# Bias in bf16 parts, a streamed gather and a moved combine in a mixture-of-experts loop

### What does this kernel compute?

```python
logits = h @ w_router + b_router
top_v, top_i = lax.top_k(logits, 4)
top_w = jax.nn.softmax(top_v, axis=-1)
# for every expert e, over the tokens that chose it:
gu = xb @ w_e1[e] + b_e1[e]            # w_e1[e]: 1024 x 2048
g, u = jnp.split(gu, 2, axis=-1)
g = jnp.minimum(g, 7.0)
u = jnp.clip(u, -7.0, 7.0)
act = g * jax.nn.sigmoid(1.702 * g) * (u + 1.0)
out = act @ w_e2[e] + b_e2[e]          # w_e2[e]: 1024 x 1024
y[token] += out * wts
```

### Which lines change?

Three things change in the expert part. The E1 bias was one fp32 row per expert (a matmul over 32 rows); it is now held as three bf16 parts stacked in 96 rows, which are split once by ScalarE and VectorE ahead of the experts, and the bias matmuls are bf16 over 96 rows. The gather had slices of h2 stationary and `pick` moving (16 matmuls of 64 columns) and gave the transposed tokens directly; now `pick` is stationary and h2 streams (4 matmuls of 512 columns), ScalarE copies the rows out of PSUM, four transposes turn them, and VectorE copies the result to `hsel`. The combine moves from between the E1 chunks to behind the gather, and the scatter transposes go ahead of those of the activation.

```diff
-        b_e1 = z_lru[:, 0:2048]
-        hsel = v3(z_attn, 0, KT, BLOCK)
+        b_e1 = z_lru[0:3 * EXPERTS, 0:2048]
+        b_e1_parts = [z[0:3 * EXPERTS, 1024:1536].bitcast(BF16) for z in (z_t, z_c)]
+        h_rows = z_lru[:, 0:512]
+        hsel = v4(z_attn, 0, 4, 2, BLOCK)
...
-        bias_pick = z_t[0:EXPERTS, 256:256 + BLOCK]
+        bias_pick = z_t[0:3 * EXPERTS, 256:256 + BLOCK // 2].bitcast(BF16)
...
             def gather(count):
                 pe.wait_ge(picked, count)
-                for k in range(KT):
-                    for t in range(TT):
-                        mm = pe.matmul(ps[:, 7, k * BLOCK:(k + 1) * BLOCK], h2[:, t, k * P:(k + 1) * P], pick[:, t, :],
-                                       start=(t == 0), stop=(t == TT - 1))
+                for t in range(TT):
+                    for c in range(2):
+                        mm = pe.matmul(ps[64 * c:64 * (c + 1), 7, :], pick[:, t, :], h2[:, t, 512 * c:512 * (c + 1)],
+                                       start=(t == 0), stop=(t == TT - 1), tile_position=(0, 64 * c))
                 mm.then_inc(gathered, 1)
+
+            def turn_rows(count):
+                pe.wait_ge(rows_out, count)
+                for m in range(4):
+                    mm = pe.transpose(ps[:, 7, m * P:(m + 1) * P], h_rows[:, m * P:(m + 1) * P], ident[:, :])
+                mm.then_inc(turned, 1)
...
             gather(1)
+            turn_rows(1)
...
                             pe.matmul(ps[64 * c:64 * (c + 1), 4 + b, :], bias_pick[:, :],
-                                      b_e1[0:EXPERTS, b * D + 512 * c:b * D + 512 * (c + 1)], start=True, stop=False,
+                                      b_e1_parts[b][:, 512 * c:512 * (c + 1)], start=True, stop=False,
                                       tile_position=(0, 64 * c))
...
-                        if k == 1:
-                            pe.wait_ge(o_done, done + 1)
-                            combine()
 
                     gather(done + 2)
-
-                    pe.wait_ge(act_done, done + 1)
-                    for c in range(4):
-                        mm = pe.transpose(ps[:, 6 - c // 2, c % 2 * P:(c % 2 + 1) * P], g_u[:, c * P:(c + 1) * P], ident[:, :])
-                    mm.then_inc(act_t_ps, 1)
+                    pe.wait_ge(o_done, done + 1)
+                    combine()
+
+                    pe.wait_ge(g_done, done * 3 + 1)
                     for t in range(TT):
                         mm = pe.transpose(ps[:, 4, t * P:(t + 1) * P], scat[:, t].rearrange("p a s -> p (a s)"), ident[:, :])
                     mm.then_inc(act_t_ps, 1)
+                    pe.wait_ge(act_done, done + 1)
+                    for m in range(4):
+                        mm = pe.transpose(ps[:, 6 - m // 2, m % 2 * P:(m % 2 + 1) * P], g_u[:, m * P:(m + 1) * P], ident[:, :])
+                    mm.then_inc(act_t_ps, 1)
+                    turn_rows(done + 2)
...
+            for i, q in enumerate((1, 2, 2)):
+                own = slice(EXPERTS * q, EXPERTS * (q + 1))
+                dve.wait_ge(b1_cast, (1, 1, 3)[i])
+                for b in range(2):
+                    ins = dve.tensor_tensor(b_e1[own, b * D:(b + 1) * D], b_e1[own, b * D:(b + 1) * D],
+                                            b_e1_parts[b][own, :], ALU.subtract)
+                ins.then_inc(b1_sub, 1)
...
-                    dve.wait_ge(gathered, done + 2)
-                    dve.tensor_copy(hsel[:, :, :], ps[:, 7, :].rearrange("p (k s) -> p k s", k=KT)).then_inc(hsel_done, 1)
-                    dve.wait_ge(act_t_ps, done * 2 + 1)
+                    dve.wait_ge(act_t_ps, done * 2 + 2)
                     dve.tensor_copy(act_t[:, 0:2].rearrange("p a b c -> p (a b c)"), ps[:, 6, 0:T]).then_inc(act_t_d, 1)
+                    hsel_out(done + 2)
...
-            load(b_e1[0:EXPERTS, :], a["b_e1"][0], moe_loaded)
+            for q in range(3):
+                load(b_e1[EXPERTS * q:EXPERTS * (q + 1), :], a["b_e1"][0], b1_loaded)
...
+            def rows_from_ps(count):
+                act.wait_ge(gathered, count)
+                act.activation(h_rows, ps[:, 7, :], ACT.Copy).then_inc(rows_out, 1)
```

More of the change, by code:

```diff
@@ L126, in layer @@
         fold = sb("fold", [P, EXPERTS])
-        expert_hot = sb("expert_hot", [EXPERTS, EXPERTS + 1])
+        expert_hot = sb("expert_hot", [3 * EXPERTS, EXPERTS + 1])
         eps = sb("eps", [P, 1])
@@ L217, in layer @@
         x_loaded, rows_loaded, small_loaded, x_again = sem("x_loaded"), sem("rows_loaded"), sem("small_loaded"), sem("x_again")
-        late_loaded, moe_loaded, pad_set = sem("late_loaded"), sem("moe_loaded"), sem("pad_set")
+        late_loaded, moe_loaded, pad_set, b1_loaded = sem("late_loaded"), sem("moe_loaded"), sem("pad_set"), sem("b1_loaded")
         out_stored = sem("out_stored")
@@ L240, in layer @@
         mod_row_done, bc_ps, bc_done = sem("mod_row_done"), sem("bc_ps"), sem("bc_done")
-        bias_split = sem("bias_split")
+        bias_split, b1_cast, b1_sub = sem("bias_split"), sem("b1_cast"), sem("b1_sub")
         y_ps, zero_set = sem("y_ps"), sem("zero_set")
@@ L248, in layer @@
         route_t_ps, route_t_done = sem("route_t_ps"), sem("route_t_done")
-        picked, gathered, hsel_done = sem("picked"), sem("gathered"), sem("hsel_done")
+        picked, gathered, rows_out, turned, hsel_done = (sem(n) for n in ("picked", "gathered", "rows_out", "turned", "hsel_done"))
         g_done, sig_done, act_done = sem("g_done"), sem("sig_done"), sem("act_done")
@@ L628, in _ @@
             pe.wait_ge(rank_done, 1)
+            pe.wait_ge(b1_cast, 4)
             def experts(turn, q, p):
@@ L645, in experts @@
                             for c in range(2):
-                                mm = pe.matmul(ps[64 * c:64 * (c + 1), 4 + b, :], hsel[:, k, :],
+                                mm = pe.matmul(ps[64 * c:64 * (c + 1), 4 + b, :], hsel[:, k % 4, k // 4, :],
                                                w[:, b * D + 512 * c:b * D + 512 * (c + 1)], start=False, stop=(k == KT - 1),
@@ L707, in _ @@
                 dve.tensor_copy(fold[32 * q:32 * (q + 1), :], ident[32 * q:32 * (q + 1), 32 * q:32 * (q + 1)])
-            dve.tensor_copy(expert_hot[:, 0:EXPERTS], ident[0:EXPERTS, 0:EXPERTS])
-            step(dve.tensor_copy(expert_hot[:, EXPERTS:], ident[0:EXPERTS, 0:1]))
+            for q in range(3):
+                own = slice(EXPERTS * q, EXPERTS * (q + 1))
+                dve.tensor_copy(expert_hot[own, 0:EXPERTS], ident[own, own])
+                ins = dve.tensor_copy(expert_hot[own, EXPERTS:], ident[own, EXPERTS * q:EXPERTS * q + 1])
+            step(ins)
             dve.wait_ge(rows_t, 1)
@@ L1061, in pick_tokens @@
                     dve.tensor_scalar(pick[:, t, :], slot_no[:, 0, :], rank[:, t, e], None, ALU.is_equal)
-                dve.tensor_scalar(bias_pick[:, :], ones[0:EXPERTS, 0:BLOCK], expert_hot[:, e], None, ALU.mult).then_inc(picked, 1)
+                dve.tensor_scalar(bias_pick[:, :], ones_b[0:3 * EXPERTS, 0:BLOCK], expert_hot[:, e], None,
+                                  ALU.mult).then_inc(picked, 1)
             pick_tokens(slice(0, 1))
@@ L1079, in _, with hsel_out @@
             dve.tensor_tensor(more_i[:, :], passes_f[:, 1:2], passes_f[:, 3:4], ALU.add).then_inc(rank_done, 1)
-            dve.wait_ge(gathered, 1)
-            dve.tensor_copy(hsel[:, :, :], ps[:, 7, :].rearrange("p (k s) -> p k s", k=KT)).then_inc(hsel_done, 1)
+            def hsel_out(count):
+                dve.wait_ge(turned, count)
+                dve.tensor_copy(hsel.rearrange("p m c s -> p (m c s)"), ps[:, 7, :]).then_inc(hsel_done, 1)
+            hsel_out(1)
             def experts(turn, q, p):
@@ L1328, in _, with b1_part @@
                 load(b_e2[64 * c:64 * c + EXPERTS, :], a["b_e2"][0, :, 512 * c:512 * (c + 1)], moe_loaded)
+            act.wait_ge(b1_loaded, 16 * 3)
+            def b1_part(i, own):
+                if i:
+                    act.wait_ge(b1_sub, i)
+                for b in range(2):
+                    ins = act.activation(b_e1_parts[b][own, :], b_e1[own, b * D:(b + 1) * D], ACT.Copy)
+                ins.then_inc(b1_cast, 1)
+            b1_part(0, slice(0, 3 * EXPERTS))
             act.wait_ge(bc_ps, 1)
             act.activation(g1_bc, ps[:, 6:8, :].rearrange("p a b -> p (a b)"), ACT.Copy).then_inc(bc_done, 1)
+            b1_part(1, slice(EXPERTS, 2 * EXPERTS))
+            b1_part(2, slice(2 * EXPERTS, 3 * EXPERTS))
             act.wait_ge(bc_ps, 2)
             act.activation(sh2_bc, ps[:, 6:8, :].rearrange("p a b -> p (a b)"), ACT.Copy).then_inc(bc_done, 1)
+            b1_part(3, slice(2 * EXPERTS, 3 * EXPERTS))
             act.activation(stats[:, 12:13], eps[:, 0:1], ACT.Sqrt)
@@ L1363, in _ @@
             act.activation(g2_bc, ps[:, 6:8, :].rearrange("p a b -> p (a b)"), ACT.Copy).then_inc(bc_done, 1)
+            def rows_from_ps(count):
+                act.wait_ge(gathered, count)
```

(8 more changed lines are left out.)

### What did one profiled run look like?

How to read it: one execution, slowest core, us unless ns; L and a number is a source line. 1 busy time by engine, 2 the same in 40 slices (tenths; PEclk the granted TensorE clock), 3 DMA queues, 4 the chain that set the end, 5 groups by cost and what they waited for, 6 DMA issues and landing times.

```text
span 1257.0 us, 16212 instructions
## 1 busy us (share of the span) xinstructions
PE 1201.1 (96%) x6281; PEld 597.2 (48%) x6281; DVE 306.6 (24%) x772; ACT 152.1 (12%) x338; POOL 20.9 (2%) x33
## 2 busy tenths in 40 slices
PE   3999899989999999999999999999999999999996
PEld 0888788545444444444444444444444444444443
DVE  0545564061111111121111111121111111121113
ACT  2214751130000000000000000000100000000001
POOL 1012000000000000000000000000000000000000
PEclk9999999997999999999999999999999999999999
DMA  9995444985999999999999999999999999999990
GB/s 354 345 345 176 134 136 134 362 331 229 406 417 417 418 418 418 418 418 418 418 418 417 419 417 418 418 418 418 417 417 417 417 417 418 417 417 418 418 393 35
DMA packets 106322, 460.61 MB, mean 366 GB/s; under 512 B 8746, under 2 KB 33746, under 8 KB 72469
## 3 DMA queue, kind: packets, MB, share of 16 engines
q1 hardware_dynamic: 103328, 456.18, 91.0%
q10 hardware_dynamic: 2965, 4.05, 1.0%
HBM read 459.15 MB, written 1.05 MB: 366 GB/s over the span
## 4 chain that ended last, share of the span: by engine, by line
PE 91%; DVE 3%; ACT 2%; DMA 2%; issue 1%; SPq 0%; DVEq 0%
PE ps L646 36%; PE ps L671 18%; PE ps L601 10%; PE ps L417 10%; PE ps L609 5%; PE ps L636 5%; PE ps L536 2%; DMA ring<-in_w_ada 2%; PE ps L658 1%; ACT z_q L1371 1%; PE ps L505 1%; PE ps L415 1%; ACT z_p L1233 1%; PE ps L513 0%; PE ps L461 0%
## 5 line engine op out<-in xcount | busy, mean ns | idle before, releaser
L646 PE MATMUL ps<-ring,z_attn 128*64 128x512 f32 x2048 | 455.0, 597 | 0.0
L646 PEld LDWEIGHTS ps<-ring,z_attn 128*64 128x64 f32 x2048 | 141.7, 137 | 307.9 <-issue 307.9
L671 PE MATMUL ps<-ring,z_q 128*64 128x512 f32 x1024 | 226.8, 594 | 15.9 <-ACT z_q L1371 15.9
L417 PE MATMUL ps<-z_h,ring 128*128 128x256 f32 x672 | 149.1, 383 | 1.1 <-DVE z_h L731 1.1
L671 PEld LDWEIGHTS ps<-ring,z_q 128*64 128x64 f32 x1024 | 84.6, 137 | 137.5 <-issue 114.9
L417 PEld LDWEIGHTS ps<-z_h,ring 128*128 128x128 f32 x672 | 128.1, 192 | 20.0 <-DVE mod_a L726 1.3
L601 PEld LDWEIGHTS ps<-z_t,z_h 128*128 128x128 f32 x1056 | 123.7, 196 | 26.0 <-issue 26.0
L601 PE MATMUL ps<-z_t,z_h 128*128 128x64 f32 x1056 | 128.0, 281 | 0.0
L1098 DVE TENSOR_SCALAR z_attn<-ps 128x512 f32<-128x512 f32 x32 | 22.1, 691 | 412.2 <-PE ps L646 412.2
L1369 ACT ACTIVATE z_attn<-z_attn 128x512 f32<-128x512 f32 x32 | 20.2, 631 | 817.3 <-DVE z_attn L1098 817.3
L1111 DVE COPY z_q<-ps 128x512 f32<-128x512 f32 x32 | 22.1, 691 | 231.2 <-PE ps L671 231.2
(11 more groups left out here) (238 smaller groups left out, 555.6 us busy)
## 6 DMA issues: line engine op xcount, KB each, us to landing
ring<-in_w_e SPq DMA_DIRECT2D x384, 1024.0 KB, 14.4
ring<-in_w_ada SPq DMA_DIRECT2D x24, 1024.0 KB, 6.5
ring<-in_w_in SPq DMA_DIRECT2D x22, 1024.0 KB, 12.0
ring<-in_w_out SPq DMA_DIRECT2D x4, 1024.0 KB, 5.0
z_attn<-in_x ACTq DMA_DIRECT2D x1, 1024.0 KB, 5.2
z_gate<-in_x ACTq DMA_DIRECT2D x1, 1024.0 KB
out<-z_lru ACTq DMA_DIRECT2D x2, 512.0 KB, 2.7
ring<-in_w_rg SPq DMA_DIRECT2D x2, 256.0 KB, 8.8
```

The source lines that it names most:

```text
L417: mm = pe.matmul(dst, w[:, k, i * P:(i + 1) * P], h_t[:, k, :], start=(k == 0), stop=(k == KT - 1))
L646: mm = pe.matmul(ps[64 * c:64 * (c + 1), 4 + b, :], hsel[:, k, :], w[:, b * D + 512 * c:b * D + 512 * (c + 1)], start=False, stop=(k == KT ...
L671: mm = pe.matmul(ps[64 * c:64 * (c + 1), 6, :], act_t[:, k % 4, k // 4, :], w[:, (k % 2) * D + 512 * c:(k % 2) * D + 512 * (c + 1)], start ...
```

### How long did it take before?

| what | value |
|---|---|
| median time of 3 executions | 1249.39 us (1248.83 to 1250.38) |
| the profiled execution, its span | 1257.0 us |
| TensorE busy (PE) | 1201.1 us, 96% |
| weight loads of TensorE (PEld) | 597.2 us, 48% |
| VectorE / ScalarE busy | 306.6 us / 152.1 us |
| DMA over the span | 460.61 MB, mean 366 GB/s |
| E1 matmuls, line 646, busy | 455.0 us |
| E2 matmuls, line 671, busy | 226.8 us |
| gather matmuls, line 601, busy | 128.0 us |
| combine matmuls, line 609, busy | 65.6 us |
| bias matmuls of E1, line 636, busy | 63.6 us |
| 620.80 to 681.20 us: PE busy, DMA share, GB/s | 59.41 us, 1.02, 418 |
| start of two successive experts' bias matmuls | 649.43 and 679.21 us |
| first gather | starts at 282.02 us, lasts 6.93 us |
| first bias matmuls | start at 288.88 us, last 3.68 us |
| granted TensorE clock, 280 to 290 us | 0.59 |
| first transfer that waits for a used slot | issued at 296.08 us |

### What happened to the run time?

The kernel now needs 1.5% less time.

The change takes the kernel from 1249.89 us to 1234.0 us (medians of 4 executions each), a ratio of 0.985 with a 95% interval of 0.981 to 0.989. The forecast was 1228.4 us, with a range of 1221 to 1236. The profiled execution of before, 1257.0 us of span, is one of the longer ones of its kernel: a stretch of low clock at the first gather cost it about 6.5 us, so the difference of the two spans (24.5 us) overstates the change.

A forecast was written before the change was run, and what follows sets the result against it. TensorE looked like the bound before, with transfers slightly slower but hidden by the ring's lead; after, transfers set the end. From 1249.4 us, 17 at the tail and 4 at the start came off, giving 1228.4 us, range 1221 to 1236.

The forecast's parts named there:

- What bounds the kernel: Expert part: TensorE sets the end before, at 29.78 us per expert; after, the weights' transfers do, at 30.1 us.
- the ring's lead: Weight chunks landed ahead of TensorE: transfers end near 1223.7 us, the last second product at 1245.0; the change uses this up.
- TensorE's time per expert: Expert part: about 27.1 us per expert on TensorE after the change, from 29.78; most of the saving will not arrive.
- the new wait in front of E2: Before the second product, with the combine moved under VectorE's activation chain: the wait stays near 0.5 us.
- The term of the tail: End of the last expert: TensorE ends 4.3 us after the last landing instead of 21.3, saving 17 us.
- The term of the start: First expert: shorter gather and bias, less copies and transposes, start it and the ring's refill earlier, net 4 us.
- The sum: Whole kernel: 1249.4 us less 17 and 4 gives 1228.4 us, range 1221 to 1236.
- The bias splitting: Before the experts: it falls into idle VectorE and ScalarE time before 256 us.
- The way to a slower kernel: Expert part: waits for chunks lower the clock, 33.9 us per expert, about 1376 us; chance of slower 0.05.

The follow-up runs named there:

- E1: Not a run: each expert's first matrix product, which computes gu from weight chunks; E2 is the second product.
- light transfers: Each E1 chunk transferred only for its first 1024 of 2048 columns: kernel before 1250.45 us (ratio 0.999), changed kernel 1138.63 us.
- the second trace of each kernel: Kernel before and changed kernel, each run again with no edit: medians 1257.03 us (ratio 1.002) and 1232.31 us (ratio 0.984).

### Why was the prediction right, and which terms were off?

- **What bounds the kernel: right.** The forecast said that TensorE sets the end before, that the weights' transfers at 418 GB/s are already slightly slower, 30.1 us per expert against 29.78, and that the ring's lead hides it (the chunks that lie ready in SBUF before TensorE needs them). With a third of the experts' bytes left out the kernel before still took 1250.45 us (ratio 0.999), so the transfers did not set its end. With the same bytes left out of the changed kernel it took 1138.63 us, so there they do.
- **The main cause, and where the saving went.** The change made TensorE faster than the transfers, so that the end of the transfers now sets the time. In the expert part, from the start of the first E1 to the end of the last E2, TensorE needs 840.0 us in the changed kernel when the transfers are light (284.86 to 1124.9), and 951.1 before, likewise with light transfers (285.78 to 1236.9). The change thus took 111 us of work off TensorE. With all bytes the same stretch takes 934.0 us (286.21 to 1220.2): 94 of the 111 us came back as waits for chunks. The gain is mostly the lead, spent once. The last E2 used to end 21.4 us after the last transfer and now ends 5.7 us after it.
- **Each of three cuts below the transfers' pace gave this gain, once.** The bf16 bias alone gave 1234.73 us, the gather and combine alone 1234.85, both together 1234.0 and 1232.3 in two sets. Had the gain of 15.9 us followed each half's share of TensorE's saving, the bias alone would have stayed near 1243 us.
- **TensorE's time per expert: near.** Forecast 27.1 us, measured 26.26 with light transfers. The E1 bias takes 0.43 us until E1 starts instead of 0.5, E1 without the combine in its middle 13.7 instead of the 14.0 of the kernel before, and the new wait in front of E2 is 0.13 us instead of 0.5. None of it reaches the end, since both are under the transfers' 30.1.
- **The term of the tail was mis-sized: 17 us forecast, 15.6 measured (15.0 with the second trace of each kernel).** The forecast let the last E2 end 4.3 us after the last landing instead of 21.3. It ended 5.7 us after it, and 21.4 before. The forecast had taken 10.0 us from the landing of E1's last chunk to that of the last E2 chunk. In the trace TensorE starts on E1's last chunk at 1206.2 us and the transfers end at 1214.5, 8.3 us apart. A chunk is thus, by this reckoning, usable about 1.7 us after the point at which the bytes have it complete. The other parts of this term, 1.8 us for the last chunk and the gap of 5.2 (5.3 forecast) before E2's 7.1, came as forecast.
- **The term of the start was mis-sized: 4 us forecast, 2.7 measured (3.6 with the second trace of each kernel).** It took the first gather (6.93 us) and bias (3.68 us) at a low clock as the usual case, and took the result off a median whose executions were not of that kind. An execution of the kernel before (with light transfers) at full clock needed 5.48 us from the gather's start to E1, and the change needs 4.15: 1.3 us gained. The other 1.4 us come from the transfers: from the first one that waits for a used slot to the last landing they took 927.6 us before (296.08 to 1223.7) and 926.2 after (288.32 to 1214.5). In the first 34 us of this stretch, all at full clock, the old kernel freed slots too slowly to keep the queue busy, 373 GB/s on average against 393:

```profile
296.00:330.00 34.00, 33.50 (x170) 13.74 (x168) 6.54 (x17) 1.29 (x3) 0.00 (x0) 1.00 0.95 373
...
288.30:322.30 34.00, 33.87 (x164) 13.28 (x162) 6.63 (x17) 1.89 (x4) 0.00 (x0) 1.00 0.99 393
```

- **The sum.** Counted from the first gather to the end of the span, the kernel at full clock went from 968.5 (measured with light transfers, which leave the time of the kernel before as it is) to 950.4 us, 18.1 in all, against 21 forecast. The terms give 15.6 + 2.7, less 0.4 by which the part behind the last E2 is longer, so 17.9. Both terms were forecast too large, so no error covered another; the range was wide enough for them. The medians differ by 15.9; the rest lies ahead of the first gather, which started anywhere from 278.7 to 282.1 us in the eight traces of the study, with no order by kernel.
- **The bias splitting: free, as forecast.** The casts and subtractions ran from 233.7 to 249.1 us, and the first reading of the mixer's output by ScalarE stayed where it was, 256.32 us before and 256.35 after.
- **The way to a slower kernel did not come.** The forecast gave 1 in 20 to waits that pull the clock down. TensorE was busy 54.6 of 60.4 us, in stretches broken by waits of 0.55 us, at a granted clock of 1.00, the 2.4 GHz level. The Trainium skill, in "TensorE: Matmul & The Clock Gate", Part 1, says that the clock follows how busy the engine has been; this stretch agrees, with 90% busy at a clock of 1.00, but does not test it.

### What carries over to other kernels?

Before work is taken off an engine that is 96% busy, look at the queue that feeds it. Here a DMA share of 1.0 and a time to landing that grew from 10 to 19 us over the kernel meant that the feeder was already the slower side, and that three savings of different size returned little more than the lead that was left at the end. That lead can be read off in advance: it is the time from the last landing to the end of the last consumer, less the shortest such tail. To learn which side holds, halve some of the bytes and nothing else, once in each kernel.

### What was not expected of the hardware?

- **The rate of weights from HBM.** From 346 us on, when the refill of the ring was well under way, to the last chunks it held 416 to 419 GB/s in every slice, whether TensorE set the pace or waited, at a DMA share of 1.02. The Trainium skill, in "DMA: Bandwidth & Descriptors", "Where 436 GB/s comes from", puts the fabric's ceiling at 435 GB/s, and says in the same place that for transfers between HBM and SBUF a limit of about 358 binds, one core's half of 716 GB/s; here one core alone drew 418, so for a kernel on one core the measurement decides against the second figure, and it sits 4% under the first.
- **The queue did not hold 16 chunks.** When TensorE waits for chunks, a slot is freed 15 to 16 chunks (about 39 us) before its new content is needed, yet the time from issue to landing stayed at 22 to 23 us, about 9 chunks of 2.5 us. The rest of the time lies ahead of the issue, in the SyncE queue (the chain names SPq at 32%). It cost nothing, as the transfers ran without a gap. What limits it was not tested.
- **The same program meets a low clock in some executions.** The three traces that show it (the kernel before, twice, and gather and combine alone) have a mean granted clock of 0.57 to 0.68 at 280 to 290 us, a mixture of the 1.2 and 2.4 GHz levels; in both of the kernel before TensorE had been busy for 6.85 of the 10 us ahead of it. With light transfers the kernel before had 6.95 us of work in those 10 us, and the changed kernel in its first trace 6.85, at a clock of 1.00. So the busy time of those 10 us does not tell the two kinds apart. The low clock cost the kernel before 6.5 us from the first gather to the end: 975.0, against 968.5 with light transfers at full clock. By their times, 18 of its 40 executions were of this kind. Neither of the two traces of the changed kernel shows it; its other six executions cannot be sorted by their times, as they lie within 4 us of each other. Whether the change makes it rarer stays open.
